# Three extra matmuls at the start, halo rows copied at another place, output tiles in groups of three, in a gated-MLP and conv-FFN layer

**Profiler page.** One profiled execution on the slowest core, in us unless ns is written; L12 is line 12 of the kernel. 1 busy time (PEld: TensorE's weight loads), 2 busy tenths in 40 slices (PEclk: granted clock), 3 DMA queues, 4 the chain that ended last, 5 costly groups with the idle time before them and its releaser, 6 DMA issues.

```text
span 375.8 us, 6329 instructions; the slowest of 8 cores (373.9 to 375.8 us)
## 1 busy us (share of the span) xinstructions
PE 364.1 (97%) x2484; PEld 337.6 (90%) x2484; DVE 266.5 (71%) x409; ACT 216.2 (58%) x350; POOL 41.3 (11%) x68
## 2 busy tenths in 40 slices
PE   3999999999999999999999999999999999999994
PEld 3888888898999999999999999999999998888883
DVE  3584369588677786665699999998888888345421
ACT  5752695888355436535476668666566655434313
POOL 1002103200133250101231000000000000000001
PEclk9999999999999999999999999999999999999998
DMA  7999333355546424655463457765555655554302
GB/s 193 306 325 275 116 114 112 112 169 134 203 150 237 144 89 156 227 179 184 166 207 120 167 177 216 222 189 190 187 169 179 207 175 170 177 213 160 122 2 112
DMA packets 19326, 65.29 MB, mean 174 GB/s; under 512 B 2272, under 2 KB 3424, under 8 KB 19168
## 3 DMA queue, kind: packets, MB, share of 16 engines
q1 hardware_dynamic: 19152, 64.87, 53.0%
q10 hardware_dynamic: 144, 0.01, 0.0%
HBM read 63.82 MB, written 1.05 MB: 173 GB/s over the span
## 4 chain that ended last, share of the span: by engine, by line
PE 83%; issue 8%; POOL 3%; DVE 2%; DMA 1%; ACT 1%; POOLq 0%; SPq 0%; ACTq 0%
PE ps L788 79%; PE ps L889 3%; POOL mixed L770 2%; DMA w_raw<-weights 1%; POOL mixed L768 1%; DVE w_lo L465 1%; PE ps L988 0%; DVE operand_a L535 0%; DVE mixed L511 0%; PE ps L812 0%; ACT w_hi L313 0%; PE ps L851 0%; PE ps L849 0%; PE ps L818 0%; DVE scratch L730 0%
## 5 line engine op out<-in xcount | busy, mean ns | idle before, releaser
L465 DVE TENSOR_TENSOR w_lo<-w_raw,w_hi 128x1024 fp32r<-128x1024 f32 x112 | 138.7, 1241 | 71.4 <-ACT w_hi L313 71.0
L313 ACT ACTIVATE w_hi<-w_raw 128x1024 fp32r<-128x1024 f32 x112 | 118.0, 1055 | 97.2 <-PE ps L788 94.9
L788 PE MATMUL ps<-operand_a,w_hi 128*128 128x258 f32 x768 | 138.6, 282 | 0.3 <-DVE operand_a L535 0.3
L788 PEld LDWEIGHTS ps<-operand_a,w_hi 128*128 128x128 f32 x768 | 119.0, 189 | 0.5 <-DVE operand_a L535 0.5
L788 PE MATMUL ps<-operand_a,w_lo 128*128 128x258 f32 x384 | 108.8, 283 | 0.0
L788 PE MATMUL ps<-operand_b,w_hi 128*128 128x258 f32 x448 | 82.3, 285 | 0.0
L788 PEld LDWEIGHTS ps<-operand_a,w_lo 128*128 128x128 f32 x384 | 72.5, 189 | 0.0
L788 PEld LDWEIGHTS ps<-operand_b,w_hi 128*128 128x128 f32 x448 | 69.4, 189 | 0.3
L788 PE MATMUL ps<-operand_b,w_lo 128*128 128x258 f32 x224 | 63.3, 282 | 0.0
L788 PE MATMUL ps<-w_hi,operand_c 128*128 128x512 f32 x176 | 55.6, 395 | 0.0
L788 PE MATMUL ps<-w_hi,operand_a 128*128 128x512 f32 x168 | 53.2, 395 | 0.0
(11 more groups left out here) (99 smaller groups left out, 302.0 us busy)
## 6 DMA issues: line engine op xcount, KB each, us to landing
w_raw<-weights SPq DMA_DIRECT2D x112, 512.0 KB, 3.4
x<-x_t SPq DMA_DIRECT2D x8, 192.0 KB, 8.3
w_raw<-weights SPq DMA_DIRECT2D x4, 256.0 KB, 5.6
row<-v_bias SPq DMA_DIRECT2D x1, 1024.0 KB, 8.3
out<-scratch SPq DMA_DIRECT2D x4, 256.0 KB, 2.2
b_s<-gate_bias SPq DMA_DIRECT2D x1, 516.0 KB, 13.3
row<-out_gain SPq DMA_DIRECT2D x1, 512.0 KB, 7.0
ws<-gate_w SPq DMA_DIRECT2D x1, 256.0 KB, 9.9
```

The lines of the kernel that those rows point to most:

```text
L313: nc.scalar.activation(w_hi[:, p % SPLIT, :], w_raw[:, p % RAW, :], ACT.Copy).then_inc(w_hi_ready, 1)
L465: nc.vector.tensor_tensor(w_lo[:, p % SPLIT, :], w_raw[:, p % RAW, :], w_hi[:, p % SPLIT, :].bitcast(f32), ALU.subtract).then_inc(w_ready, 1)
L788: mm = nc.tensor.matmul(out_ap, left[l], right[r], start=first and n == 0, stop=last and n == 2)
```

**Old kernel.**

- median of 3 runs: 377.49 us (377.3, 377.49, 400.32)
- the profiled execution, its time: 377.61 us
- the profiled execution, its span on the slowest core (core 2): 375.8 us (373.9 to 375.8 on the 8 cores)
- TensorE busy: 364.1 us, 97% of the span
- VectorE busy: 266.5 us, 71%
- ScalarE busy: 216.2 us, 58%
- GpSimd busy: 41.3 us, 11%
- TensorE in the chain that ended last: 83%
- TensorE idle before its first matmul: 5.7 us

**Reference program.**

```python
def layer(x):                      # x: (1, 2048, 1024) float32
    h = rms_norm(x, a_norm_g)
    z = gelu(h @ w_in + b_in);  u, v = split(z, 2)        # 2048 features each
    v = rms_norm(v, v_norm_g)                             # chunks of 128 tokens, 4 groups
    v = einsum('gts,bcsgd->bctgd', tril(w_s), v) + b_s
    x = x + (u * v) @ w_out
    h = rms_norm(x, ffn_norm_g)
    z = causal_dwconv(h @ w_up, conv_w) + conv_b;  g, v = split(z, 2)   # 2 * 2816 features, 3 taps
    x = x + (silu(g) * v) @ w_down
    return rms_norm(x, final_norm_g)
```

**Change tried.** Three float32 matmuls of `ones` with `ones` (128 columns) run on TensorE once the first x tile has landed; nothing reads what they write. VectorE copies its halo rows one panel earlier in its program, ahead of the split of another weight panel, and TensorE runs the first mix ahead of the turn of the halo rows. The output tiles go in groups of three, three and two, where they went in pairs: the first-half products of a group and then its second-half products; the panels on the host are stacked to suit.

```diff
-    OUT_ORDER = [(2 * pair + i, half) for pair in range(KT // 2) for half in range(2) for i in range(2)]
+    OUT_GROUPS = ((0, 1, 2), (3, 4, 5), (6, 7))
+    OUT_ORDER = [(m, half) for group in OUT_GROUPS for half in range(2) for m in group]
+    WARM_UP = 3
...
-                if p == U0 + MIX_LAG:
+                if p == U0 + MIX_LAG - 1:
                     dve.wait_ge(rows_cleared, 1)
                     for g in range(1, GROUPS, 2):
                         dve.wait_ge(halo_summed, g + 1)
...
+            pe.wait_ge(x_loaded[0], 16)
+            pe.wait_ge(constants, 1)
+            for _ in range(WARM_UP):
+                nc.tensor.matmul(ps[:, NORM_BANKS[0], 0:P], ones[:, :], ones[:, :], start=True, stop=True)
...
                 if i == MIX_LAG - 1:
                     halo_sums()
+                if i >= MIX_LAG:
+                    mix(i - MIX_LAG)
                 if i == MIX_LAG:
                     halo_turn()
-                if i >= MIX_LAG:
-                    mix(i - MIX_LAG)
...
-                             (lambda k: pe.wait_ge(gated_ready, k + 1)) if n < 4 else None)
+                             (lambda k: pe.wait_ge(gated_ready, k + 1)) if n < 6 else None)
...
-    out_panels = halves.reshape(2, kt // 2, 2, P, PANEL).transpose(1, 0, 2, 3, 4).reshape(-1, P, PANEL)
+    out_panels = np.stack([halves[half, m] for group in ((0, 1, 2), (3, 4, 5), (6, 7)) for half in range(2) for m in group])
```

**Effect.** New time over old: 0.996, so close to no change.

| | before | after |
|---|---|---|
| median of all executions | 377.64 us (377.22 to 400.32, 12) | 384.63 us (375.61 to 418.85, 12) |
| ratio after to before | | 0.996, 95% interval 0.9948 to 0.9972 |
| profiled execution, its time | 377.61 us | 375.68 us |
| its span, slowest core | 375.8 us | 374.0 us |
| its span, mean of the 8 cores | 375.15 us | 373.36 us |

The ratio is 1.5 us (377.64 x 0.004).

The account below looks back on a forecast made before the run. TensorE was taken to bound the kernel; 0.7 us at the start, 0.35 us at the halo rows and 0.25 us at the gated tile sum to 1.3 us, so 377.5 - 1.3 = 376.2 us, range 374.9 to 377.5.

Parts of the forecast that it names:

- TensorE bounds the kernel: From its first product to the closing normalisation TensorE is busy nearly without a gap; a microsecond taken off shortens the total.
- The two waits: TensorE's waits for the halo rows' copy, 0.35 us, and for a gated tile before a second-half product, 0.25 us, both go.
- the copy's place on VectorE: Halo turn: issuing VectorE's copy before the weight split, with a mix ahead of the transpose, removes the 0.35 us wait.
- a third first-half product: Output products: another first-half product, several microseconds long, ahead of the second-half product covers its 0.25 us wait for its gated tile.
- The extra matmuls: Start: three matmuls, 1.3 us at half pace, fit before the first product and save 0.7 us, anything from 0 to 1.5.
- the slow stretch: Start: about 14 matmuls at the lower clock level by pace, up to some 11.9 us; expected to start and end 1.4 us sooner.
- The way to the other side: VectorE hands later panels over late, or warm-ups end after 5.74 us and delay the first product: about 378.3 us; slower 0.01.

**Why the total came out as forecast, and two of its terms did not.**

The main cause of the measured gain, 0.4% or 1.5 us, is that two waits of TensorE in the middle of the kernel are gone: the one for the halo rows and the one for the last gated tiles. The stretch that holds both fell from 147.5 us to between 146.2 and 146.4 us on every core, and with the extra matmuls taken out of the change again the mean span of a core was still 1.5 us shorter than before (373.84 against 375.36 us), of 1.8 us for the whole change beside it (373.57 us). The forecast of 376.2 us, with a range from 374.9 to 377.5, met the measured 376.1 us (377.64 x 0.996), but by two errors that cancel: that it came so close is luck.

- That TensorE bounds the kernel and a microsecond taken from it comes off the end held. After the stretch with the waits every core needed the same 189.8 to 190.4 us to its end in before and in after.
- The two waits were put at 0.35 + 0.25 = 0.6 us, from the idle time that the timeline prints before the matmul that waited. This term was mis-sized by half: it is 1.1 to 1.3 us. Start to start, the halo turn cost 0.63 us more before than after, and the gated tile 0.50 us. A matmul of 258 columns is listed with 0.28 us while the next one starts 0.12 us after it, so the listed idle time begins some 0.16 us after the moment when the next matmul would have started. The page "TensorE: Matmul & The Clock Gate" of the Trainium skill, section Single matmul latency, has a single bf16 matmul take a fixed 166 ns more than its columns at the full clock; the 0.16 us of this trace agree, though the ends of matmuls are modelled in this profile, so that this is no measurement of its own. At the turn 0.37 us are listed, but it started 0.65 us after the product before it (92.21 - 91.56), which is 0.53 us off the pace, and the first matmuls after the stop lose a little more. On four of the eight cores the stretch fell by 0.2 us more than these two places, in steps of some 0.03 us during the mixes that follow; why only there, these runs do not show.
- That the copy's place on VectorE was the cause of the first wait held: with the copy alone moved ahead of a weight split of 1.23 us the wait was gone on all eight cores and 0.55 us with it. Running a mix ahead of the turn was not needed for that; from product to product it takes off another 0.07 us. The forecast took the wait to be of one size, 0.35 us, which it is not: of the 32 traced cores with the copy in its old place, 29 have it listed with 0.29 to 0.38 us and three with 0.85 to 0.92 us, and with the copy moved ahead none of 32 has it. What made VectorE late on those three stays open.
- That a third first-half product covers the last gated tiles held: with the grouping alone their wait was gone and 0.5 us with it.
- The extra matmuls were put at 0.7 us, as if the slow stretch began and ended 1.4 us sooner. This is the step that failed outright. They fit ahead of the first product, as forecast (it started at 5.49 us in the mean of the cores, 5.58 before), but the slow stretch ended only some 0.6 us sooner and not 1.4 us: the first matmul with the next one less than 0.3 us behind it starts at 9.40 us in the mean of the 20 traced cores with three extra matmuls, and at 9.98 us in the mean of 28 without. Alone, they took 0.26 us off the mean span of a core, and 0.27 us beside the rest of the change, with standard errors of 0.12 and 0.16. On the same cores the first 36 matmuls took 10.18 us with the extra matmuls and 10.44 us without; under 9.8 us were four of the 20 and none of the 28. On core 3 of after the first nine products took 3.98 us, as on the slowest core before (3.97 us).
- The way to the other side, weight panels handed over late because VectorE now waits for the halo sums first, did not happen: in after no core has a wait for a panel after the first product.

**What to carry to other kernels.**

Price a stall of TensorE from start to start against the pace of its neighbours, not by the idle column: here the true cost was 0.5 to 0.6 us where 0.24 and 0.37 us were listed. Where an engine with a queue in order serves both a ring of weights and a small copy that TensorE waits for, look at what stands ahead of the copy; moving it past one 1.23 us split was worth as much as the whole wait. An effect that differs from core to core at the start of a program is judged by the spans of many cores, and the parts that are the same on all of them by a stretch that leaves the start out; a single time of the slowest core says neither. With the output tiles in groups of three alone it was 378.22 us, more than before, although the edit took 0.5 us out of the stretch: that core had its first product 0.7 to 1.4 us later than the others, and a halo wait 0.5 us longer.

**What the runs showed of the hardware.**

The first products ran at 0.43 to 0.45 us per matmul of 512 columns, which is the lower of the two clock levels (1.2 GHz) by pace, against 0.23 us later. The granted clock in the rows reads 1.00 over the same stretch, so the pace is what shows it here. The page "TensorE: Matmul & The Clock Gate" of the Trainium skill, Part 1, says that "the default state is throttled, and activity releases the throttle". The runs agree in that eight extra matmuls from 1.12 us on had the pace up by the first product on two of eight cores, and kept it through a gap of 1.18 us on one of them. Not expected was that on five cores the same 3.8 us of extra matmuls, followed by 0.6 to 1.4 us of idling, brought nothing that shows: their first 36 matmuls took 10.48 us in the mean, as in before, and the pace rose between 10.0 and 10.8 us.
